# w_ada in four column quarters, squares added on VectorE, norms on 260 columns, and slots 0 and 1 worked on by pairs of row blocks

**Profiler page.** How to read it: one execution, slowest core, us unless ns; L and a number is a source line. 1 busy time by engine, 2 the same in 40 slices (tenths; PEclk the granted TensorE clock), 3 DMA queues, 4 the chain that set the end, 5 groups by cost and what they waited for, 6 DMA issues and landing times. The chain is left out here.

```text
span 586.4 us, 10401 instructions; the slowest of 8 cores (577.6 to 586.4 us)
## 1 busy us (share of the span) xinstructions
PE 491.1 (84%) x4266; PEld 393.4 (67%) x4266; DVE 353.8 (60%) x597; ACT 211.4 (36%) x452; POOL 217.9 (37%) x294
## 2 busy tenths in 40 slices
PE   4845999999999999699876965995999799399985
PEld 2402999999999978466544653764878688378742
DVE  0293643755738238586649575995888854244356
ACT  3504754333243124266304513552436222112220
POOL 0020245544444010000189505993289578600000
PEclk9955999999999999879768876998899999889998
DMA  8997122425333276201100001100100000006240
GB/s 234 338 338 243 33 77 73 153 78 190 105 113 134 95 228 194 75 27 36 46 0 1 1 1 54 29 29 28 28 3 1 2 3 3 1 1 210 81 144 36
DMA packets 15120, 50.79 MB, mean 87 GB/s; under 512 B 1504, under 2 KB 4960, under 8 KB 14048
## 3 DMA queue, kind: packets, MB, share of 16 engines
q1 hardware_dynamic: 15072, 50.12, 26.7%
HBM read 44.34 MB, written 5.77 MB: 85 GB/s over the span
## 5 line engine op out<-in xcount | busy, mean ns | idle before, releaser
L662 PE MATMUL PS<-HH,SPLIT 128*128 128x390 f32 x528 | 104.2, 330 | 4.5 <-DVE HL L540 4.2
L662 PEld LDWEIGHTS PS<-HH,SPLIT 128*128 128x128 f32 x528 | 87.5, 192 | 7.2 <-issue 6.5
L1071 POOL TENSOR_TENSOR XS<-XS,TMP 128x31 f32<-128x31 f32 (+15 forms) x124 | 74.3, 599 | 9.7
L1069 POOL TENSOR_TENSOR TMP<-NT,XS 128x31 f32<-128x31 f32 (+15 forms) x124 | 69.9, 563 | 9.7
L281 POOL TENSOR_TENSOR SPLIT<-WR,SPLIT 128x1024 fp32r<-128x1024 f32 x11 | 27.4, 2491 | 109.7 <-ACT SPLIT L334 109.7
L662 PE MATMUL PS<-HL,SPLIT 128*128 128x390 f32 (+1 forms) x264 | 57.9, 328 | 0.0
L1436 DVE TENSOR_TENSOR PLACE<-PS,RH 128x512 f32<-128x512 f32 (+1 forms) x60 | 37.3, 633 | 29.3 <-PE PS L1508 28.6
L558 DVE SCALAR_TENSOR_TENSOR X<-PS,PRM,X 128x128 f32<-128x128 f32 x72 | 19.4, 343 | 51.6 <-ACT X L363 51.6
L1508 PE MATMUL PS<-PLACE 128*128 128x128 f32 x288 | 44.2, 296 | 4.1 <-DVE PLACE L1436 4.1
L662 PEld LDWEIGHTS PS<-HL,SPLIT 128*128 128x128 f32 x264 | 43.9, 192 | 0.0
L569 DVE RECIPROCAL X<-X 128x1024 f32<-128x1024 f32 (+1 forms) x6 | 36.1, 6012 | 12.7 <-ACT X L373 12.7
(11 more groups left out here) (253 smaller groups left out, 1017.8 us busy)
## 6 DMA issues: line engine op xcount, KB each, us to landing
WR<-in_w_slots SPq DMA_DIRECT2D x27, 512.0 KB, 4.9
LEFT<-in_w_ada SPq DMA_DIRECT2D x8, 1024.0 KB, 21.3
keys<-X SPq DMA_DIRECT2D x8, 576.0 KB, 5.0
KR<-keys SPq DMA_DIRECT2D x12, 384.0 KB, 3.6
X<-in_xt SPq DMA_DIRECT2D x8, 520.0 KB, 10.3
RSTD<-in_w_ada SPq DMA_DIRECT2D x4, 512.0 KB, 4.3
LEFT<-in_w_ada SPq DMA_DIRECT2D x4, 512.0 KB, 4.1
SA<-in_w_out SPq DMA_DIRECT2D x3, 512.0 KB, 7.4
```

Of the source, the lines that this page charges most:

```text
L662: m = pe.matmul(PS[:, slot_banks(n) + b, 0:hi - lo], w[:, n % 2, k, :], h[:, k, lo:hi], start=(k == 0 and term == 0), stop=(k == KD - 1 an ...
L1069: link(pool.tensor_tensor(t, NT[:, j + 1:32, j].unsqueeze(2).broadcast_to((P, low, left)), XS[:, j, 0:left].unsqueeze(1).broadcast_to((P, ...
L1071: step = pool.tensor_tensor(XS[:, j + 1:32, 0:left], XS[:, j + 1:32, 0:left], t, ALU.add)
```

**Old kernel.**

| what | value |
|---|---|
| median of 3 runs | 587.44 us (586.33 to 606.39) |
| the profiled execution | 588.26 us; span of its slowest core (core 4) 586.4 us |
| mean granted TensorE clock, core 4 | 0.907 of full speed |
| TensorE matmul busy | 491.1 us, 84% of the span |
| VectorE, ScalarE, GpSimd busy | 353.8, 211.4, 217.9 us |
| HBM read | 44.34 MB |
| slot matmuls on HH (L662, 390-column form) | 528, 104.2 us |

**Computes.**

```python
c_act = jax.nn.silu(c)
mod = jnp.einsum('bd,de->be', c_act, w_ada[l]) + b_ada[l]     # 1024 x 3072
shift, scale, gate = jnp.split(mod, 3, axis=-1)
h = rms_norm(x, g_pre[l]) * (1.0 + scale[:, None, :]) + shift[:, None, :]
proj = jnp.einsum('btd,dp->btp', h, w_in[l])
q, k, v, g_att, rwkv_in, g_rwkv = jnp.split(proj, split_idx, axis=-1)
...
y_att = axial_gqa_attention(q, k, v, q_norm_g[l], k_norm_g[l])
rwkv_in = centered_shift(rwkv_in, shift_taps[l])
...
mixed = jnp.concatenate([y_att * jax.nn.silu(g_att), y_rwkv * jax.nn.silu(g_rwkv)], axis=-1)
out = jnp.einsum('btm,md->btd', mixed, w_out[l])
x = x + gate[:, None, :] * rms_norm(out, g_post[l])
```

**Change tried.** Of w_ada's shift and scale columns, each transfer now brings the columns of two row blocks of h (256 of shift, 256 of scale) for one block of 128 rows; 32 such transfers stand where 8 did, all into buffers of their own. Behind the first quarter comes weight slot 0, behind the second slot 1. The squares of x are added on VectorE, and one set of four matmuls sums them over the channels into four groups of 32 partitions, 260 columns each. Root and reciprocal work on that shape, and four matmuls by FIRST spread the result to all partitions.

Shift and scale are then made, turned and applied quarter by quarter: after each quarter two row blocks of h are modulated, and TensorE works slot 0 and slot 1 on these two while it makes the modulation rows of the next quarter between them. The matmuls of a slot are the same as before, in the same order within the slot; slot 0 ends with its row blocks 6 and 7 in the last round. From slot 2 on nothing is changed. With PARTS = 4, K_OF_PART is 2 and COLS_OF_PART is 256.

```diff
-        ONES = sb("ONES", [P, P])
+        ONES, FIRST = sb("ONES", [P, 32]), sb("FIRST", [P, P])
         AM, BM = sb("AM", [P, KD]), sb("BM", [P, KD])
 
-        in_left = 6
-        WA = [LEFT[:, k % in_left * 2 * D:(k % in_left + 1) * 2 * D] for k in range(KD)]
+        PARTS = 4
+        K_OF_PART, COLS_OF_PART = KD // PARTS, D // PARTS
+        in_left = 12
+        not_yet = [WR[:, 2].rearrange("p k n -> p (k n)"), g["PRD"][:, :, :, :].rearrange("p j z n -> p (j z n)"), CS[:, 0], CS[:, 1]]
+        homes = not_yet + [LEFT[:, n * D:(n + 1) * D] for n in range(in_left)]
+        WA = [a[:, u * 2 * COLS_OF_PART:(u + 1) * 2 * COLS_OF_PART] for a in homes for u in range(PARTS // 2)]
         own_h = HO[:, :, :].rearrange("p a b -> p (a b)")
-        SQX = [LEFT[:, in_left * 2 * D:in_left * 2 * D + XW], own_h]
-        CB = LEFT[:, in_left * 2 * D + XW:][:, 0:KD * 32].rearrange("p (k n) -> p k n", k=KD)
+        SQX = [LEFT[:, in_left * D:in_left * D + XW], own_h]
+        CB = LEFT[:, in_left * D + XW:][:, 0:KD * 32].rearrange("p (k n) -> p k n", k=KD)
...
+        QUAD = XW // 4
+        SUMSQ, RS4 = RSTD[:, :], RSTD[:, 0:QUAD]
+        by_quad = lambda a: a.rearrange("p (g n) -> p g n", g=4)
...
                 for k in range(KD):
                     sp.dma_start(X[:, k, :], xt[k * P:(k + 1) * P, :]).then_inc(s_x[k], 16)
-                for k in range(KD):
-                    if k >= in_left:
-                        sp.wait_ge(p_ada, k - in_left + 1)
-                    sp.dma_start(WA[k], w_ada[k * P:(k + 1) * P, 0:2 * D]).then_inc(s_ada[k], 16)
-                    if k == 3:
-                        sp.dma_start(WR[:, 0], w_slots[0]).then_inc(s_w[0], 16)
-                    if k == 5:
-                        sp.dma_start(CST[:, :], consts[:, 0:KEPT]).then_inc(s_ident, 16)
-                for n in range(1, WRING):
+                sp.dma_start(CST[:, 0:P], consts[:, 0:P]).then_inc(s_ident, 16)
+                for part in range(PARTS):
+                    for k in range(KD):
+                        rows = w_ada[k * P:(k + 1) * P, 0:2 * D].rearrange("p (s h n) -> p s h n", s=2, h=PARTS)[:, :, part]
+                        sp.dma_start(WA[part * KD + k].rearrange("p (s n) -> p s n", s=2), rows).then_inc(s_ada[part * KD + k], 16)
+                    for n in range(part * 2 // (PARTS // 2), min((part + 1) * 2 // (PARTS // 2), 2)):
+                        sp.dma_start(WR[:, n], w_slots[n]).then_inc(s_w[n], 16)
+                sp.dma_start(CST[:, P:KEPT], consts[:, P:KEPT]).then_inc(s_blocks, 16)
+                sp.wait_ge(p_ada, len(not_yet) * PARTS // 2)
+                for n in range(2, WRING):
...
-                        sp.wait_ge(p_mod, 1)
+                        sp.wait_ge(p_mod, PARTS)
...
+                pool.memset(FIRST[:, :], 0.0).then_inc(g_one, 1)
+                pool.wait_ge(g_one, 2)
+                for group in range(4):
+                    pool.memset(FIRST[32 * group:32 * group + 1, :], 1.0).then_inc(g_one, 1)
...
-                    if k >= 2:
-                        act.wait_ge(p_sq, k - 1)
-                    act.activation(SQX[k % 2], X[:, k], ACT.Square).then_inc(a_sq, 1)
-
-                act.wait_ge(p_sq, KD)
-                act.activation(RSTD[:, 0:780].rearrange("p (a n) -> p a n", a=2), PS[:, 0:2, 0:390], ACT.Sqrt, scale=1.0 / D, bias=prm("eps_norm"))
-                act.activation(RSTD[:, 780:XW], PS[:, 2, 0:260], ACT.Sqrt, scale=1.0 / D, bias=prm("eps_norm")).then_inc(a_rs, 1)
+                    if k >= 3:
+                        act.wait_ge(d_sq, k - 2)
+                    act.activation(SQX[k % 2] if k else SUMSQ, X[:, k], ACT.Square).then_inc(a_sq, 1)
+
+                act.wait_ge(p_sq, 1)
+                act.activation(RS4, PS[:, 7, 0:QUAD], ACT.Sqrt, scale=1.0 / D, bias=prm("eps_norm")).then_inc(a_rs, 1)
+                act.wait_ge(p_rs, 1)
+                act.activation(by_quad(RSTD[:, :]), PS[:, 2:6, 0:QUAD], ACT.Copy).then_inc(a_rc, 1)
 
                 def high(n):
                     act.wait_ge(s_w[n % WRING], 16 * (n // WRING + 1))
...
                         act.wait_ge(p_mm, n - 1)
                     act.activation(WH[:, n % 2], WR[:, n % WRING], ACT.Copy).then_inc(a_wh, 1)
 
+                def modulations(part):
+                    act.wait_ge(p_ada, KD * (part + 1))
+                    at = slice(part * HALF // PARTS, (part + 1) * HALF // PARTS)
+                    act.activation(MODS[:, at], PS[:, 6, at], ACT.Copy).then_inc(a_mods, 1)
+
                 def modulate(k):
                     act.wait_ge(d_xn, k + 1)
                     act.activation(X[:, k], X[:, k], ACT.Identity, scale=AM[:, k:k + 1], bias=BM[:, k:k + 1]).then_inc(a_h, 1)
...
                 def h_high(k):
                     act.wait_ge(d_h, k + 1)
                     act.activation(HH[:, k], X[:, k], ACT.Copy).then_inc(a_hh, 1)
-                high(0)
-                act.wait_ge(p_ada, KD)
-                act.activation(MODS, PS[:, 6, :], ACT.Copy).then_inc(a_mods, 1)
-                act.wait_ge(d_mod, 2)
-                modulate(1)
-                for k in range(0, KD, 2):
-                    h_high(k)
-                    if k + 3 < KD:
-                        modulate(k + 3)
-                    h_high(k + 1)
+                for part in range(PARTS):
+                    modulations(part)
+                    if part == 0:
+                        high(0)
+                    act.wait_ge(d_mod, part + 1)
+                    first, end = part * K_OF_PART, (part + 1) * K_OF_PART
+                    modulate(first + 1)
+                    for k in range(first, end, 2):
+                        h_high(k)
+                        if k + 3 < end:
+                            modulate(k + 3)
+                        h_high(k + 1)
+                        if k == 0:
+                            high(1)
                 act.activation(HO[:, :, :], X[:, :, XW - HALO:XW], ACT.Copy).then_inc(a_ho, 1)
-                high(1)
...
+                for k in range(1, KD):
+                    dve.wait_ge(a_sq, k + 1)
+                    if k > 1:
+                        dve.wait_ge(d_sq, k - 1)
+                    dve.tensor_tensor(SUMSQ, SUMSQ, SQX[k % 2], ALU.add).then_inc(d_sq, 1)
                 dve.wait_ge(a_rs, 1)
-                dve.reciprocal(RSTD[:, :], RSTD[:, :]).then_inc(d_rs, 1)
-                dve.wait_ge(d_rs, 1)
-                for k in range(KD):
-                    dve.wait_ge(s_x[k], 16)
-                    dve.tensor_tensor(X[:, k], X[:, k], RSTD[:, :], ALU.mult).then_inc(d_xn, 1)
-                dve.wait_ge(p_mod, 1)
-                turned_mods = PS[:, 7, :].rearrange("p (b g r) -> p g b r", b=4, g=4)[:, :, :, 0]
-                by_group = lambda a: a.rearrange("p (g b) -> p g b", g=2)
-                dve.tensor_tensor(by_group(AM[:, :]), turned_mods[:, 2:4], by_group(prms("b_scale", 0, KD)), ALU.add)
-                dve.tensor_tensor(by_group(BM[:, :]), turned_mods[:, 0:2], by_group(prms("b_shift", 0, KD)), ALU.add).then_inc(d_sum, 1)
-                dve.wait_ge(d_sum, 1)
-                dve.scalar_tensor_tensor(out=AM[:, :], in0=AM[:, :], scalar=1.0, in1=prms("g_pre", 0, KD), op0=ALU.add, op1=ALU.mult).then_inc(d_mod, 2)
-                dve.wait_ge(d_mod, 2)
+                dve.reciprocal(RS4, RS4).then_inc(d_rs, 1)
+                dve.wait_ge(a_rc, 1)
+
+                def x_normed(first, end):
+                    for k in range(first, min(end, KD)):
+                        dve.wait_ge(s_x[k], 16)
+                        dve.tensor_tensor(X[:, k], X[:, k], RSTD[:, :], ALU.mult).then_inc(d_xn, 1)
+
+                def modulations(part):
+                    dve.wait_ge(p_mod, part + 1)
+                    ks, n = slice(part * K_OF_PART, (part + 1) * K_OF_PART), part * K_OF_PART
+                    turned_mods = PS[:, 7, part * HALF // PARTS:(part + 1) * HALF // PARTS].rearrange("p (b g r) -> p g b r", g=4, r=32)[:, :, :, 0]
+                    by_group = lambda a: a.rearrange("p (g b) -> p g b", g=2)
+                    dve.tensor_tensor(by_group(AM[:, ks]), turned_mods[:, 2:4], by_group(prms("b_scale", n, K_OF_PART)), ALU.add)
+                    dve.tensor_tensor(by_group(BM[:, ks]), turned_mods[:, 0:2], by_group(prms("b_shift", n, K_OF_PART)), ALU.add).then_inc(d_sum, 1)
+                    dve.wait_ge(d_sum, part + 1)
+                    dve.scalar_tensor_tensor(out=AM[:, ks], in0=AM[:, ks], scalar=1.0, in1=prms("g_pre", n, K_OF_PART), op0=ALU.add, op1=ALU.mult).then_inc(d_mod, 1)
+                    dve.wait_ge(d_mod, part + 1)
...
-                modulate(0)
-                edges(0)
-                for k in range(1, KD, 2):
-                    edges(k)
-                    if k + 1 < KD:
-                        modulate(k + 1)
-                    h_low(k - 1)
-                    if k + 1 < KD:
-                        edges(k + 1)
-                    h_low(k)
```

(108 more changed lines are left out.)

**Predicted.** Transfers bound the start, TensorE the slots behind. Slot 0 starts near 29 us, but serial rounds end it near 75 instead of 70.1 and key squares come at 94 instead of 90.3: +3 to +4 us, so 590.5 us, range 583 to 603.

**Effect.** Change in run time: +2.6%.

The changed kernel took 602.61 us (median of 4 runs, 601.81 to 605.43), the kernel before 588.16 us beside it: a ratio of 1.0265, 95% interval 1.0215 to 1.0315. The changed kernel is slower by some 15.6 us. The profiled execution took 602.63 us; its slowest core, core 7, spans 600.9 us.

What follows compares the result with a forecast made beforehand.

Steps and rivals of the forecast that it cites:

- What bounds the stage behind: Weight slots behind the change: TensorE bounds them, from 64 us on busy for 16.7 of 17 us at full clock.
- The gap between rounds: Between rounds TensorE waits for copy, transpose, modulation and high copy: some 3.6 us on a quarter, 4.6 before.
- The start of slot 0: First slot matmul: inputs there at about 23 us, same 6 us chain, so slot 0 begins near 29 instead of 56.
- The length of the rounds: Rounds of slot work, clock half in part of each: 11 us for round one, 13 for the next two.
- The chain behind slot 0: After slot 0's end: taps need 6.7 us more, slot 1's key squares come 19 us after it, at 94 instead of 90.3.
- The sum: Whole kernel: +3 to +4 us, none of the 27 us returned; within 2% had chance 0.75.
- The strongest rival: Gaps keep TensorE at 0.50 in all rounds, 19 us each; slot 0 ends near 88; slower by over 2%: 0.20.

**Why the kernel became slower, and where the prediction was right or wrong.**

**The main cause.** The change starts slot 0 some 21 us earlier (35.5 us instead of 56.2) and ends it 15 us later (85.3 instead of 70.15), and slot 2 hangs on its end. Slot 0 ends late because it is worked in four rounds that follow one another: TensorE works two row blocks of h for slots 0 and 1, only behind that work has it made and turned the next quarter of shift and scale, and then it waits while the next two blocks are modulated. Behind slot 0's end come its taps (VectorE's shift out of its banks), ScalarE's work on slot 0's output (the ranks), slot 1's own shift and then slot 1's key squares, on which TensorE does norm matmuls inside slot 2. In every kernel measured these norm matmuls begin 19.8 to 20.6 us behind slot 0's end on the slowest core, and on every core of every kernel slot 2 ends 24.7 to 27.3 us behind it. With slots 0 and 1 put back whole behind the modulations, all other parts of the change kept, the kernel took 588.74 us, the time of the kernel before (ratio 0.9998, 0.9966 to 1.0030). With the rounds kept, and only the modulation rows of the next quarter and their turning put ahead within each, it took 588.52 us (1.0018, 0.9993 to 1.0043). With only slot 0 in the rounds it took 593.88 us (1.0097).

**What bounds the stage behind: right.** The forecast was that TensorE bounds the slots, so that a shift at slot 2 goes through to the end. Slot 2 ended 16.2 us later on the mean of the eight cores, and the kernel took 15.6 us longer.

**The gap between rounds: right.** It was put at 3.6 us; from the last row of a quarter, ended at 47.1, to the next slot matmul at 50.59 it took 3.5, and the same in the other two. That makes 10.4 us of the 17.3 us by which slot 0 ended earlier with the rows put ahead. The other 6.9 us are for the most part work at the lower clock behind the gaps: the granted clock was 0.88, 0.88 and 0.66 in rounds two to four, and 1.00 in all of them once the gaps were filled. The Trainium skill says, in "TensorE: Matmul & The Clock Gate", Part 1, that throttled is TensorE's default state and activity releases it; the rounds with and without gaps agree.

**The start of slot 0: wrong by 6.5 us, the largest miss.** The step said that x, the first quarter and the first weights (6.9 MB) are there near 23 us, at 335 GB/s, and that the same 6 us as before follow, so slot 0 begins near 29. It began at 35.5. The last block of x came only at 19.9 us, and slot 0's weights at 28.1 (issued at 19.9, landed 8.2 later). The 335 GB/s were not there from the start: the first 15 us brought 237 GB/s, and 236 in the kernel before. By 19.9 us some 4.9 MB had come (an estimate from 237 GB/s over 15 us and 280 over the next 4.9), of which x and what was issued ahead of w_ada are 4.5, so the slow start explains more of x's delay than w_ada's transfers beside it; neither was tried. In the kernel before the last block of x came at 19.2 us (issued at 5.5, landed 13.7 later), where the wait for w_ada hid it. Behind it stands a chain that the sum left out: square, add, sum by TensorE, root, reciprocal (1.78 us), spreading (1.25), copy (1.04) and the norming of two blocks (2.39) end at 30.66, later than the last row of the first quarter (29.4). Then VectorE's small operation on the modulations took 2.32 us instead of 0.16, beside GpSimd's on slot 0's weights. With GpSimd's held back the next VectorE operation took the time instead, slot 0 began no earlier, and the kernel took 605.77 us.

**The length of the rounds: 0.5 to 1.5 us too short each.** The forecast took 11, 13 and 13 us, and 9 for slot 0's part of the last; they took 11.7, 14.5, 14.1 and 9.5. With the start this puts the end of slot 0 at 85.3 instead of 75: 6.5 + 0.7 + 1.5 + 1.1 + 0.5 = 10.3.

**The chain behind slot 0: right in length, wrong in the sum.** Its taps were said to take 6.7 us and the key squares 19 us; slot 2 began 6.7 us (92.03 - 85.29) and the squares came 18.6 us (103.85 - 85.29) behind slot 0's end. But the sum set their forecast start, 75 + 19 = 94, against their end before, 90.3 (89.18 + 1.14). Start against start it is 94 against 89.2, so the forecast's own terms give +4.9 us, not +3 to +4.

**The sum: wrong.** +3 to +4 us and "within 2%" were forecast, and it was +15.6. The mechanism was named with its direction; the term that was mis-sized is when slot 0 ends, 75 us in the forecast and 85.3 in the trace, by its late start above all. The strongest rival, 604 us, came near the measured time by luck. It had the clock at 0.50 in all rounds and rounds of 19 us, while they took 14.1 to 14.5 at 0.88, and a late start made up for that. It does not add up either: from a start at 29, its rounds at half clock (15.8, 19.4 and 19.4 us, and 9.5 for slot 0's part of the last) end slot 0 near 93, not 88.

**Rivals.** The 1 KB pieces of w_ada, put alone into the kernel before, cost 3.6 us there (591.99 us, 1.0061), where the last of w_ada is awaited; in the changed kernel no round waits for a transfer. The smaller root and reciprocal are no loss either, as the kernel with whole slots has them. Two halves instead of four quarters took 594.27 us: fewer gaps, but a later start (42.7 us).

**Where the gain of the early start went.** With the gaps filled, TensorE had slots 0 and 1 done at 70.8 us instead of 82.2, and the kernel was no faster: slot 0's end had moved by 2 us only (68.0 instead of 70.15), and the chain behind it made TensorE wait 4.0 us for the taps and then for the key squares (norm matmuls at 87.81 instead of 90.73 us). Interleaving slot 1 spends the lead on work that fits behind slot 0's end anyway: with only slot 0 in the rounds TensorE worked all of slot 1 in those 20 us without a wait. That slot 0 first and alone with the gaps filled would win is therefore likely, but it wasn't tried.

**What to carry to other kernels.**

Before work is cut into rounds to start it earlier, find who waits for its end: an early start with a late end loses if a chain on other engines hangs on the end. In each round, put the producer's part for the next round ahead of the bulk work, or each round pays the whole latency of the producer chain (3.5 us here) and, after it, a lower clock (0.88 here). And when the transfer that hid a preparatory chain is moved away, add up that chain instruction by instruction from the last input that lands.

**What the runs showed of the hardware that I had not expected.**

VectorE and GpSimd held one another up. A VectorE operation on 128x2 elements took 2.32 us beside a GpSimd subtraction of 2.34 us and ended with it (33.16 and 33.13 us); on two other cores of the same execution, where GpSimd's began 0.3 us behind its end, it took 0.16 us. With GpSimd started later it took 0.16 us too, and the next VectorE operation took 2.94 instead of 0.82. GpSimd was held as well: its second subtraction, begun beside VectorE's norming of two blocks (37.74 us), took 3.18 us instead of 2.34, and the norming 4.56 instead of 2.39. The Trainium skill, "SBUF — State Buffer", section "SBUF: two separate sides", has it that the two share a pair of ports under an exclusive lock, held for a whole instruction, for VectorE operations in a 2-port mode, or with two SBUF inputs beside a GpSimd operation that reads SBUF. The first operation has two SBUF inputs, GpSimd's began 0.05 us ahead of it, and it agrees; whether the one of 2.94 us ran in a 2-port mode no run here shows, and by the trace it began 0.05 us ahead of GpSimd's and was held all the same.

Cutting 1 MB transfers into 256 KB ones of 1 KB pieces brought the rate from 335 to 302 GB/s while w_ada was loading, with the DMA share at 0.99 and 1.01.

The granted clock of a window isn't always the speed that the matmuls show. In the changed kernel the window from 35.5 to 47.2 us has a clock of 1.00, and yet three slot matmuls took 1.07 us in it at 37.76 and 0.64 us at 43.68, both with nothing to wait for:

```profile
37.76 1.07 PE L717 MATMUL PS<-HH,SPLIT 128*128 128x390 f32 x3
...
43.68 0.64 PE L717 MATMUL PS<-HH,SPLIT 128*128 128x390 f32 x3
```

On core 0 of the same execution the same two groups took 1.07 and 0.64 us as well, and there the windows, from 35.5 to 40 and from 40 to 47 us, show the lower clock:

```profile
35.50:40.00 4.50, 4.50 (x26) 3.36 (x27) 4.47 (x4) 1.25 (x2) 0.00 (x0) 0.50 1.01 284
40.00:47.00 7.00, 6.62 (x75) 5.36 (x74) 0.00 (x0) 0.79 (x2) 2.38 (x1) 0.98 0.87 252
```

So round one, too, most likely began at 1.2 GHz on core 7, and the record of that core lacks it; why it does is open.
